# A hybrid decoder trunk on eight cores: landing places shared with dead buffers, taps on PE in four column groups, a shifted layer norm, and an attention layer in plain fp32 with 64-column matmuls

## What was changed

- **Landing.** `raw` has 13 places, `w_hi` and `w_lo` three each (two ahead); the six split buffers, two buffers on `hid` and two on `act_hl` become landing places when they are dead: 23 in all. `raw_plan` works out which chunk takes which and on what sign. Values come ahead of queries.
- **Split.** ACT writes the high part as before; DVE alone writes the whole low part, 2048 columns. Only chunks C_CO to C_V are split.
- **Taps.** DVE does 18 taps of six tiles with both accumulators in PSUM, ACT multiplies 13 and POOL adds only those; DVE takes POOL's sum in. Tiles 6 and 7 go to PE: the tile is copied four times, shifted by 0 to 3 tokens, so that one matmul of 128 rows by 32 columns does four taps of 32 channels; 8 steps of 4 column groups per tile.
- **Layer norm.** An estimate of the mean (of two tiles) is subtracted in the taps; variance follows as mean of squares less squared mean, and the rest of the mean is subtracted while the roots run.
- **Roots.** One reciprocal square root on ACT takes the place of square root and reciprocal.
- **Layer 1.** No split but for values: plain fp32 with 64 stationary columns, one half of the weights into each half of PE's columns and of the PSUM partitions. Results are turned with the identity, four 128-column tiles at a time. The output projection and the last chunk run in two column passes so that staging of the first lies beside the second.

```diff
-RAW = 8
+RAW = 13
-SPLIT = 4
+SPLIT = 3
-AHEAD = SPLIT - 1
+AHEAD, LO_AHEAD = SPLIT - 1, 2
+ON_HIDDEN, ON_ACT = 2, 2
+SLOTS = RAW + 2 * SPLIT + ON_HIDDEN + ON_ACT
+GU_TILES = [4] * (FT // 4) + [FT % 4]
+LAST_SPLIT = C_V
...
-VEC_TAPS = 20
+VEC_TAPS = 18
-AHEAD_OF_TAPS = {(0, 13): 1, (1, 9): 2, (2, 5): 3, (3, 1): 4, (3, 17): 5, (4, 12): 6, (5, 4): 7}
+AHEAD_OF_TAPS = {(0, 16): 1, (1, 14): 2, (2, 11): 3, (3, 9): 4, (4, 7): 5, (5, 2): 6}
...
             sp.dma_start(xin[:, 0:KT // 2, :], x1[:, 0:KT // 2, :]).then_inc(x_in[0], 16)
+            sp.dma_start(chunk(0)[:, 0:CH // 2], streams[0][0][:, 0:CH // 2]).then_inc(first_half, 16)
             sp.dma_start(xin[:, KT // 2:KT, :], x1[:, KT // 2:KT, :]).then_inc(x_in[1], 16)
...
+                    if c == RAW + VEC_TILES:
+                        sp.wait_ge(preset, 3 + APADS + 2)
+                        sp.wait_ge(a_done, VEC_TILES + 1)
+                        for g, q in SENT_SPREADS:
+                            sp.dma_start(spread_at(0, g, q), spread_from(VEC_TILES, g)).then_inc(spread_in, 16)
...
-                if c < C_CO or c >= CHUNKS:
+                if c < C_CO or c > LAST_SPLIT:
...
-                cols = slice(0, lo_dve_columns(c))
-                dve.tensor_tensor(w_lo[:, slot(c), cols], chunk(c)[:, cols], w_hi[:, slot(c), cols].bitcast(F32),
-                                  ALU.subtract).then_inc(lo_dve, 1)
+                dve.tensor_tensor(w_lo[:, slot(c), :], chunk(c), w_hi[:, slot(c), :].bitcast(F32),
+                                  ALU.subtract).then_inc(lo_done, 1)
...
                 dve.wait_ge(root_ready, i + 1)
-                dve.reciprocal(like(inv_buf, dst), dst).then_inc(newton, 1)
...
+            def tap_bank(ct, chain):
+                return ps[:, ACC_BANK + ct % 2, chain * T1:(chain + 1) * T1]
+
+            def pool_taps_in(ct):
+
+                dve.wait_ge(tap_dve, VEC_TAPS * (ct + 1))
+                dve.wait_ge(pool_sum, ct + 1)
+                dve.tensor_tensor(tap_sum[:, ct % 2, :], tap_bank(ct, 0), acc_p[:, ct % 2, :], ALU.add)\
+                   .then_inc(pool_taken, 1)
...
             for f in range(FT):
                 if f >= 1:
                     gate_sum(f)
+                    up_sum(f)
                 dve.wait_ge(gs_sum, f + 1)
                 dve.tensor_tensor(gs[:, :], gs[:, :], rb[:, 0:T2], ALU.mult).then_inc(gs_done, 1)
-                lo(C_GU0 + f + AHEAD)
+                dve.wait_ge(us_sum, f + 1)
+                dve.tensor_tensor(hm[:, f % 3, :], hm[:, f % 3, :], rb[:, 0:T2], ALU.mult).then_inc(us_done, 1)
                 if f >= 1:
                     hid_product(f - 1)
-                    up_sum(f)
...
+                lo(C_GU0 + f + LO_AHEAD)
...
+            def pe_taps(i):
+
+
+                pe.wait_ge(tap_w_done, i + 1)
+                for j in range(PE_STEPS):
+                    for g in range(QUADS):
+                        at = P // QUADS * g
+                        mm = pe.matmul(ps[at:at + P // QUADS, PE_TAP_BANKS[i], 0:T1], tap_w[:, i, j, g, :],
+                                       spread[:, i, g, QUADS * j:QUADS * j + T1], start=j == 0, stop=j == PE_STEPS - 1)
+                mm.then_inc(taps_pe, 1)
...
-            def token_product(c, bank, acts, ks, first, last):
-
-                split_ready(c)
-                for n, k in enumerate(ks):
-                    for w in (w_hi, w_lo):
-                        mm = pe.matmul(ps[:, bank, :], acts[:, k].rearrange("p a t -> p (a t)"),
-                                       w[:, slot(c), n * 512:(n + 1) * 512], start=first and n == 0 and w is w_hi,
-                                       stop=last and n == len(ks) - 1 and w is w_lo)
+            def token_tile(bank, acts, k, weights, first, last):
+
+
+                for e in range(2):
+                    mm = pe.matmul(ps[e * TQ:(e + 1) * TQ, bank, 0:weights.shape[2]], acts[:, k, :], weights[:, e, :],
+                                   start=first, stop=last)
+                return mm
+
+            def token_product(c, s, acts, ks):
+
+                pe.wait_ge(*has_landed(c))
+                tiles = chunk(c).rearrange("p (k e n) -> p k e n", k=len(ks), e=2)
+                for n, k in enumerate(ks):
+                    mm = token_tile(stage_bank(s), acts, k, tiles[:, n], k == 0, k == KT - 1)
                 mm.then_inc(products, 1)
```

More of the change, by code:

```diff
@@ L138, in product_marks @@
             chunk_end[C_DN0 + t // TILES] = n
-    for c in range(C_K, CHUNKS):
+    for c in PE_ORDER[C_K:]:
         if c == C_K:
@@ L452, in _ @@
             sigmoid(0)
-            act.wait_ge(cst_in_done, 16)
-            diags, splits = 0, C_CO
-            for ct in range(KT - 1):
+            splits = C_CO
+            for ct in range(VEC_TILES):
                 act.wait_ge(a_done, ct + 1)
@@ new lines, in _, with low_part @@
+            for ct in range(VEC_TILES):
+                taps(ct)
+            def low_part(c, half):
+                at = half * CH // 2
+                pool.wait_ge(hi_done, c - C_CO + 1)
+                pool.tensor_tensor(w_lo[:, slot(c), at:at + CH // 2], chunk(c)[:, at:at + CH // 2],
+                                   w_hi[:, slot(c), at:at + CH // 2].bitcast(F32), ALU.subtract).then_inc(lo_pool, 1)
+            pool.wait_ge(a_done, KT)
+            low_part(C_CO, 0)
+            add_squares(0)
@@ L1343, in q_norm_sums @@
+            for i in range(4):
+                if i == 2:
+                    pe.wait_ge(ksq_done, 1)
+                    for a in range(PAIRS):
+                        pe.matmul(ps[:, 6, a * T2:(a + 1) * T2], blocks, k_sq[:, a, :], start=True, stop=True)\
+                          .then_inc(k_sums, 1)
+                token_product(C_Q + i, S_Q, uq, (2 * i, 2 * i + 1))
             def q_norm_sums():
@@ L1418, in _, with pass_tile @@
             values(UNITS - 1)
[L1420 to L1427 removed]
+            def pass_tile(bank, p, acts, k, weights, first, last):
+                for e in range(2):
+                    mm = pe.matmul(ps[e * TQ:(e + 1) * TQ, bank, 0:256], acts[:, k, :],
+                                   weights[:, e, 256 * p:256 * (p + 1)], start=first, stop=last)
+                return mm
@@ new lines, in _ @@
+                if i == 0:
+                    turn_stage(S_DN - 1)
+            pe.wait_ge(hid1_done, (FT // 2 - 1) // 2 + 1)
+            tiles = chunk(CHUNKS - 1).rearrange("p (a k e n) -> p a k e n", a=2, k=2, e=2)
+            for p in range(2):
+                pe.wait_ge(*(has_landed(CHUNKS - 1) if p else (last_half, 16)))
+                for kk in range(2):
+                    for e in range(2):
+                        mm = pe.matmul(ps[e * TQ:(e + 1) * TQ, DN_BANKS[p], 0:256], hid1[:, FT - 2 + kk, :],
+                                       tiles[:, p, kk, e, :], start=p == 1 and kk == 0, stop=kk == 1)
+                mm.then_inc(products if p else last_pass, 1)
```

1090 lines of the change are left out of this document (582 added, 508 removed).

## What the kernel has to compute

```python
# layer 0
a = u @ w_in + b_in                          # 1024 -> 2048
a = a[..., :d] * sigmoid(a[..., d:])
c = depthwise_causal_conv(a, dw)             # 31 taps per channel
h = h + silu(layer_norm(c, ln_g, ln_b)) @ w_out + b_out
h = h + (silu(n @ w_gate) * (n @ w_up)) @ w_down      # n = rms_norm(h)
# layer 1, K and V from one shared projection of rms_norm(h)
q = rms_norm(u @ w_q); s = q k / 8, masked to 16 meta keys and a window of 128
p = exp(s - m) / (sum exp(s - m) + exp(sink - m))
h = h + (p v) @ w_o
h = h + (silu(n @ w_gate) * (n @ w_up)) @ w_down
```

## Where the time went without the edit

| | |
|---|---|
| time, three runs | 499.87, 501.14, 501.26 us; median 501.14 |
| profiled execution, slowest core | span 504.4 us (cores 495.8 to 504.4) |
| busy, share of the span | PE 88%, PEld 81%, DVE 81%, POOL 58%, ACT 54% |
| HBM read | 93.77 MB, 186 GB/s over the span |
| granted TensorE clock, by core | 0.85 to 0.91 of full speed |

### One profiled run, no edit

How to read it: one execution, slowest core, us unless ns; L and a number is a source line. 1 busy time by engine, 2 the same in 40 slices (tenths; PEclk the granted TensorE clock), 3 DMA queues, 4 the chain that set the end, 5 groups by cost and what they waited for, 6 DMA issues and landing times.

```text
span 504.4 us, 6601 instructions; the slowest of 8 cores (495.8 to 504.4 us)
## 1 busy us (share of the span) xinstructions
PE 443.2 (88%) x2338; PEld 406.7 (81%) x2338; DVE 410.3 (81%) x583; ACT 271.0 (54%) x418; POOL 294.1 (58%) x211
## 2 busy tenths in 40 slices
PE   4999993686999999999998999987797797888787
PEld 4899992676899999999998999976686686666565
DVE  3699999998875878778786554578977999999895
ACT  2247787401735656565655644455665745465470
POOL 2058987870535365565656876627145976766373
PEclk9788886686888889999999999999887977678688
DMA  8995342002244446565656776768877999997000
GB/s 219 338 333 187 127 166 83 1 1 83 85 166 168 160 174 213 205 220 201 236 188 238 254 251 183 234 178 239 241 238 234 282 261 326 277 270 207 2 0 21
DMA packets 13568, 94.44 MB, mean 187 GB/s; under 512 B 1504, under 2 KB 1888, under 8 KB 2272
## 3 DMA queue, kind: packets, MB, share of 16 engines
q1 hardware_dynamic: 13248, 93.73, 58.0%
q10 hardware_dynamic: 288, 0.30, 0.2%
HBM read 93.77 MB, written 0.26 MB: 186 GB/s over the span
## 4 chain that ended last, share of the span: by engine, by line
DVE 38%; PE 28%; issue 17%; ACT 12%; POOL 2%; DMA 1%; DVEq 0%; ACTq 0%
PE ps L1188 10%; ACT w_hi L392 9%; DVE acc_b L850 7%; DVE acc_a L850 7%; DVE w_lo L740 7%; PE ps L1189 5%; DVE hm L1122 4%; PE ps L1220 3%; PE ps L1209 2%; DVE stage L977 2%; DVE hm L921 2%; PE ps L1444 1%; PE ps L1328 1%; ACT low L510 1%; DMA par<-parameters 1%
## 5 line engine op out<-in xcount | busy, mean ns | idle before, releaser
L655 POOL TENSOR_TENSOR w_lo<-raw,w_hi 128x896 fp32r<-128x896 f32 (+1 forms) x70 | 181.4, 2598 | 92.9 <-ACT w_hi L392 92.7
L740 DVE TENSOR_TENSOR w_lo<-raw,w_hi 128x1152 fp32r<-128x1152 f32 (+1 forms) x70 | 132.5, 1893 | 49.3 <-ACT w_hi L392 49.2
L392 ACT ACTIVATE w_hi<-raw 128x2048 fp32r<-128x2048 f32 x70 | 132.9, 1904 | 10.4 <-PE ps L1189 5.3
L1188 PE MATMUL ps<-act_hl,w_hi 128*128 128x416 f32 x322 | 102.4, 375 | 0.0
L1189 PE MATMUL ps<-act_hl,w_lo 128*128 128x208 f32 x322 | 84.5, 262 | 0.0
L1189 PEld LDWEIGHTS ps<-act_hl,w_lo 128*128 128x128 f32 x322 | 63.4, 197 | 0.1
L1188 PEld LDWEIGHTS ps<-act_hl,w_hi 128*128 128x128 f32 x322 | 62.5, 194 | 0.8
L1220 PE MATMUL ps<-u,raw 128*128 128x238 f32 x256 | 62.7, 418 | 0.0
L1220 PEld LDWEIGHTS ps<-u,raw 128*128 128x128 f32 x256 | 57.1, 223 | 5.6
L1188 PE MATMUL ps<-hid,w_hi 128*128 128x416 f32 x168 | 51.7, 371 | 0.0
L850 DVE SCALAR_TENSOR_TENSOR acc_a<-apad,par,acc_a 128x238 f32<-128x238 f32 x63 | 46.0, 730 | 0.0
(11 more groups left out here) (185 smaller groups left out, 852.7 us busy)
## 6 DMA issues: line engine op xcount, KB each, us to landing
raw<-w_ffn_gu SPq DMA_DIRECT2D x38, 1024.0 KB, 5.9
raw<-w_ffn_down SPq DMA_DIRECT2D x19, 1024.0 KB, 5.5
raw<-w_conv_in SPq DMA_DIRECT2D x8, 1024.0 KB, 20.0
raw<-w_conv_out SPq DMA_DIRECT2D x4, 1024.0 KB, 8.9
raw<-w_queries SPq DMA_DIRECT2D x4, 1024.0 KB, 5.7
raw<-w_attn_out SPq DMA_DIRECT2D x4, 1024.0 KB, 5.7
raw_act<-w_ffn_gu SPq DMA_DIRECT2D x4, 1024.0 KB, 6.7
raw_hid<-w_ffn_gu SPq DMA_DIRECT2D x2, 1024.0 KB, 8.8
```

The costliest lines, as they stand in the source:

```text
L392: act.activation(w_hi[:, slot(c), :], chunk(c), ACT.Copy).then_inc(hi_done, 1)
L655: pool.tensor_tensor(w_lo[:, slot(c), cols], chunk(c)[:, cols], w_hi[:, slot(c), cols].bitcast(F32), ALU.subtract).then_inc(lo_pool, 1)
L740: dve.tensor_tensor(w_lo[:, slot(c), cols], chunk(c)[:, cols], w_hi[:, slot(c), cols].bitcast(F32), ALU.subtract).then_inc(lo_dve, 1)
L1188: pe.matmul(*whole, start=first, stop=False)
```

## A guess before measuring

No engine bounds the whole: stage one and three were set by VectorE-GpSimd contention, stage two by PE. 97.1 + 200.2 + 26 + 8.4 + 69.5 + 4.2 = 405.4, times 0.9935 gives 403 us; range 381 to 436.

## On the chip

Run time went down by 23.6%.

The changed kernel takes 382.5 and 383.3 us; the ratio to the kernel before is 0.7645, 95% interval 0.7619 to 0.7670. All rows of the changed kernel are of core 7, which kept its clock.

The account below looks back on a forecast made before the run.

Parts of the forecast that it names:

- Granted clock: Projection and feed-forward 1: dense fp32 matmuls granted 0.81, so 2.1 us a chunk; projection 8.4, 33 chunks 69.5 us.
- Rival (a): Conv taps and stage three: four narrow matmuls at once, 3.9 us a tile, and granted clock 1.00; 380 us, chance 13%.
- Output product to keys: First output product, feed-forward 0 and keys: same matmuls at PE's pace, 200.2 us unchanged.
- Contention: Conv taps at the start: with accumulators in PSUM, VectorE's taps take 0.38 us beside GpSimd's additions instead of 0.81.
- rival (d): Conv taps: PSUM accumulators contend like SBUF ones, +30 us at the start, 432 us; 16% together with (b).
- Narrow matmuls: PE's conv taps and stage three: both narrow forms run 2.0 times as fast, 7.8 us a tile, 2.1 us a chunk.
- (b): Narrow matmuls overlap 1.5 instead of 2: chunks 2.8 us, taps 10.5; +28 and +5, 436 us; 16% together with (d).
- (c): Narrow matmuls do not overlap at granted 0.81: PE tiles +15.8, 41 chunks +86; median 504 us, chance 11%.
- Start: Start to first output product: ends at 97.1 us, 35.1 us sooner than before.
- PE is late next: Before the first output product: with contention removed PE is last, input product ending at 75.2, its tap tiles at 90.9.
- Keys to projection and end: Keys to output projection 26 us, 12.4 less than before; after the last matmul 4.2 us instead of 5.3.
- Transfers keep up: Feed-forward 1: with 23 landing places transfers stay hidden, 18 us to spare, or 6 us at granted clock 1.00.

Follow-up runs that it names:

- the shared form: Changed kernel with GpSimd again subtracting 896 of the 2048 low-half columns for 22 chunks, three split places: 403.5 us, ratio 0.8047.
- the run that undid it: Changed kernel with VectorE's two tap accumulators in SBUF again instead of PSUM: 406.9 us, cores 403.6.
- the first version of the start: Changed kernel with GpSimd's split before tile 6's copies, tile 7's input earlier, four of its copies by DMA, PE kept busy: ratio 0.7641, cores 379.1.
- the run with four places: Changed kernel with GpSimd again sharing the low half for 22 chunks, four split places and 11 raw landing places: 390.1 us, cores 386.0.

## Review

### Why the prediction was right, and where it was not

**Granted clock: the step that failed.** "I take 0.81, as dense fp32 shows it in the input product" set 33 x 2.105 us; it was 1.00, 1.75 us a chunk, and the term measured 62.3 instead of 69.5. (In the 62.3 are some 4 us in which PE turns results and sums squares, five times 0.6 us and three shorter; the prediction had put turning beside the chunks, though PE does both.) The projection gave 0.9 for the same reason. The same choice put the input product's end at 75.2; it was 65.1. In the same execution of the changed kernel core 2 was granted 0.81 from 14 to 173 us, and its input product ended at 74.4. The row I went by, of the kernel before, was of one core. Six of its eight cores had 0.81 in that stretch, but two had 1.00 on the same matmuls, and the six kept 0.81 through the output product and into feed-forward 0, where the operands are fp32r (kernel before, core 0 and then core 2; compare):

```profile
30.00:60.00 30.00, 30.00 (x151) 28.29 (x150) 29.90 (x50) 20.93 (x57) 25.91 (x37) 1.00 0.72 244
...
130.00:180.00 50.00, 49.25 (x280) 48.13 (x279) 36.68 (x65) 28.55 (x47) 23.47 (x15) 0.81 0.37 134
```

So 0.81 went with a core and a time, and not with dense fp32; what sets it, no run here shows. Rival (a), with 13%, named the condition that came and said 380. The range held because it reached down to (a), not because the sum was near.

**Output product to keys: mis-sized by 10.6 us.** I carried 200.2 over unchanged. Core 0 of the kernel before, at 1.00, took 196.9 (129.59 to 326.48), so 3.3 of it goes with the clock. Of the other 7.3, PE is idle 0.6 us here instead of 3.6, and it does 12 matmuls for the sums of squares instead of 32, 1.8 us instead of 4.0: "same matmuls" did not hold, for GpSimd now adds squares first. For the rest PE's records come a little closer together. "Zero cost" for VectorE's whole split was right: it took 2.29 us against 2.2 forecast, under PE. What the prediction did not say is that the shared form would cost 18.4 us in this kernel, with its three split places.

**Contention: right.** Taps 0.386 us apart with GpSimd adding; rival (d) said +30 for the contrary and the run that undid it gave +24.7.

**Narrow matmuls: right for halves, too low for groups.** Factor 2.0 for 64 columns, as the scores of the earlier trace rows suggested; rivals (b) and (c) fall. For 32 columns I took 2.0 too; 3.42 us a tile against 13.0 for 32 matmuls one after another (0.406 each, two input-product records of 0.203) is 3.8. The trace agrees with what the Trainium skill, TensorE: Matmul & The Clock Gate, Part 3: Packing small matmuls, says of four column groups. It saved less than it could, for PE had waited 10.7 us for the copies before it.

**Start: 6.4 us sooner, by other steps.** VectorE's taps ended about where I had them, at 71 for 73, but PE's input product did not hold its last input; nine copies, mis-sized by half, and the sent ones, which I had called covered, stood in their place. "PE is late next" held only in part: PE ended within a microsecond of VectorE, but because it had waited for the transfers.

**Keys to projection and end: right** within 1.7 and 0.7 us. No run undoes the shifted norm, the one root or the attention's part of the change, so what each of them gave is read from the table and not shown. **Transfers keep up: right**, with 1.3 us to spare rather than 6.

### To carry to other kernels

Read the granted clock of every core before a price at 0.81 or 1.00 goes into a sum; a row of the slowest core is one draw. A small transfer that a stage waits for is a risk in the queue of bulk loads: issuing nine of 30 KB took 6.1 us, eight had landed by 71.9 us and the ninth only at 75.7, and PE stood still for it. A second queue was not tried, so how much of this is the queue stays open. And where GpSimd and VectorE meet, the length of the other engine's operation is the price, so a long GpSimd operation goes where VectorE reads PSUM: in the first version of the start, ten taps beside its split of 2.36 us took 3.81 us, 0.38 each.

### What was not expected of the hardware

Two cores of one die can be granted 0.81 while the other two have 1.00: in the changed kernel's profile cores 2 and 3 had 0.81 until 173 us, cores 0 and 1 had 1.00 in the same dense stretches. A 32-partition VectorE copy of 238 columns took 0.27 us alone, 0.65 beside GpSimd's additions, and 2.32 beside one GpSimd subtraction of 2.39 us: VectorE waited for nearly all of it. The Trainium skill, SBUF — State Buffer, Who interferes with whom, says that a copy can be one of the VectorE operations that take the ports it has in common with GpSimd, and that the one who comes second waits for the whole of the other's instruction; the trace agrees. GpSimd's 896-column subtraction took 3.29 us when it started together with VectorE's, and 2.13 on average on core 1 of the run with four places, where the two met less. In 10.7 us without work PE's granted clock fell to 0.50, and its first records after it ran at half speed.
